# A ring of seven single experts in place of three pairs, the residual kept in DRAM meanwhile, and the first job's rows picked by products

### What is the reference?

```python
def hierarchical_moe(h, ...):               # h = rmsnorm(x, ffn_norm), 512 x 1024
    ...                                     # top group, top 2 of its 8 experts
    hid = silu(einsum('td,edf->tef', t, w1)) * einsum('td,edf->tef', t, w3)   # f = 256
    hid = hid * combine[:, :, None]
    out = einsum('tef,efd->td', hid, w2)
...
x = x + hierarchical_moe(h, ...)
g = sigmoid(rmsnorm(x, ple_norm) @ ple_gate_w)
x = x + g * (p @ ple_up_w)
return rmsnorm(x, final_norm)
```

### What does the change do?

1. The three slots of a pair become a ring of seven slots of one expert. Slot 6 lies where x and half of n2 were. Behind pair n the queue loads experts 2n+7 and 2n+8.
2. x is stored to DRAM before the experts (2 MB) and loaded back behind the gate weights.
3. The first job's rows are not gathered: TensorE multiplies n2 by the selection tile, in two halves. Later jobs gather as before.
4. The loads of `up_raw` and `p_sb` come later, w2 of pairs 1 and 2 earlier. Two of the eight splits of the gate weights no longer stand ahead of the last pair's jobs. TensorE's loop over pairs is unrolled, and it reads pair 0's bounds early.

```diff
+    SLOTS, TURN = 7, 4
...
+    x1_rows = nc.dram_tensor("x1_rows", (T, D), F32).ap().rearrange("(c p) d -> p c d", p=P)
...
-        w13 = [[at(f"w13_{s}{e}", (o + 16 * e) * K, [P, 2, NK, F]) for e in range(2)] for s, o in enumerate((60, 108, 16))]
-        w2 = [at(f"w2_{s}", o * K, [P, 2, FC, D]) for s, o in enumerate((92, 140, 156))]
+        w13 = [at(f"w13_{s}", o * K, [P, 2, NK, F]) for s, o in enumerate((16, 32, 60, 76, 108, 124, 0))]
+        w2 = [at(f"w2_{s}", o * K, [P, FC, D]) for s, o in enumerate((156, 164, 92, 100, 140, 148, 176))]
         sel = at("sel", 48 * K, [P, NC * 2, CAP], F32R)
+        sel_first = at("sel_first", 58 * K, [P, NC * 2, CAP], F32R)
...
-        MID_HIGH, MID_LOW = NPK + 2, NPK + 2
+        MID_HIGH, MID_LOW = NPK, NPK
...
             sp.wait_ge(units_done, U_WOUT)
-            for i in range(4):
-                load(1, i)
+            load_w13(4)
+            load_w13(5)
             sp.wait_ge(merged_done, NB + START)
-            for i in (4, 5):
-                load(2, i)
+            load_w2(0)
+            load_w2(1)
             sp.wait_ge(wout_done, NC)
-            for i in range(4):
-                load(2, i)
+            load_w13(0)
+            load_w13(1)
             sp.wait_ge(lgT_done, 2)
-            for c in range(NC):
-                sp.wait_ge(n2_stored[c], 16)
-            sp.wait_ge(rows_loaded, 16)
-            for i in (4, 5):
-                load(0, i)
-            for i in (4, 5):
-                load(1, i)
-            sp.dma_start(up_raw[:], ple_up).then_inc(up_loaded, 16)
-            sp.dma_start(p_sb[:], A["p"][0, 0].rearrange("(c p) n -> p c n", p=P)).then_inc(p_loaded, 16)
+            sp.wait_ge(n2_stored, 16 * NC)
+            for n in range(2, SLOTS - 1):
+                load_w2(n)
+            sp.wait_ge(x1_half, 2 * NC)
+            sp.dma_start(x1_rows, x[:]).then_inc(x1_stored, 16)
+            sp.wait_ge(gT_ready, 2)
+            load_w2(SLOTS - 1)
+            sp.wait_ge(x1_stored, 16)
+            load_w13(SLOTS - 1)
             sp.wait_ge(jobs_ready, 1)
...
-            for pair in range(3, PAIRS):
-                load_pair(pair, end_of(pair - 3))
+            for pair in range(PAIRS - 3):
+                units = range(2 * pair + SLOTS, min(2 * pair + SLOTS + 2, E))
+                end = end_of(pair)
+                sp.wait_ge(up_done, end)
+                for n in units:
+                    load_w13(n)
+                sp.wait_ge(down1_done, end)
+                for n in units:
+                    load_w2(n)
+                if pair == PAIRS - 7:
+                    sp.dma_start(p_sb[:], A["p"][0, 0].rearrange("(c p) n -> p c n", p=P)).then_inc(p_loaded, 16)
 
             end = end_of(PAIRS - 3)
             sp.wait_ge(up_done, end)
             sp.wait_ge(down1_done, end)
+            sp.dma_start(up_raw[:], ple_up).then_inc(up_loaded, 16)
             for q in range(4):
                 sp.dma_start(gate_raw[:, 2 * q:2 * q + 2, :], ple_gate[:, 2 * q:2 * q + 2, :]).then_inc(gate_loaded[q], 16)
+            sp.dma_start(x[:], x1_rows).then_inc(x_back, 16)
...
             def experts():
-                pair_1, pair_2 = pair_of(1), pair_of(2)
-                select(1, pair_1)
-                dve.wait_ge(idx_summed, 2)
+                select(1, pair_of(1))
+                dve.wait_ge(n2_stored, 16 * NC)
+                evacuate_picked(0)
+                pair_2 = pair_of(2)
+                indices(1)
                 select(2, pair_2)
-                indices(1)
-                evacuate_gathered(0)
+                evacuate_picked(1)
                 indices(2)
                 select(3, pair_of(3))
...
+                dve.wait_ge(x_back, 16)
                 add_experts(0)
...
+            def pick_rows(h):
+
+                for k in range(4 * h, 4 * h + 4):
+                    for c in range(NC):
+                        last = mm(bank[1 + h][:, (k % 4) * P:(k % 4 + 1) * P], n2[:, c, k, :],
+                                  sel_first[:, 2 * c:2 * c + 2, :].rearrange("p e n -> p (e n)").bitcast(F32),
+                                  start=(c == 0), stop=(c == NC - 1))
+                last.then_inc(rows_picked, 1)
...
             index_sums(0)
-            keep_clock(5)
+            pick_rows(0)
+            pe.wait_ge(jobs_ready, 1)
+            first_bounds = bounds_of(0)
             index_sums(1)
-            transpose_rows(0)
-            keep_clock(1)
+            pick_rows(1)
             index_sums(2)
-            pe.wait_ge(jobs_ready, 1)
...
-            with pe.Fori(0, PAIRS // 3 - 1) as h:
-                for s in range(3):
-                    pair_jobs(s, h * 3 + s, h)
-            pair_jobs(0, PAIRS - 4, PAIRS // 3 - 1)
-            pair_jobs(1, PAIRS - 3, PAIRS // 3 - 1)
+            for pair in range(PAIRS - 2):
+                pair_jobs(pair)
             pe.wait_ge(p_loaded, 16)
             transpose_p(0)
```

More of the change, by code:

```diff
@@ L128, in hybrid_block_program @@
         job_cmp = at("job_cmp", 50 * K, [P, JOBS, PAIRS])
-        rows_sb = at("rows_sb", 172 * K, [P, NK, P])
+        rows_sb = at("rows_sb", 188 * K, [P, NK, P])
         gT = at("gT", 184 * K, [P, NK, P])
@@ L187, in hybrid_block_program @@
         up_hi = at("up_hi", 156 * K, [P, NPK, D], F32R)
-        p_sb = at("p_sb", 188 * K, [P, NC, PLE])
+        p_sb = at("p_sb", 172 * K, [P, NC, PLE])
         fn_b = at("fn_b", 140 * K, [P, D])
@@ L234, in hybrid_block_program @@
         lgT_done, lgT_ready = sem("lgT_done"), sem("lgT_ready")
-        n2_stored = [sem(f"n2_stored{c}") for c in range(NC)]
+        n2_stored, rows_picked = sem("n2_stored"), sem("rows_picked")
         squares2, std2_ready, n2_ready, x1_T, h2T_ready, router_done = (sem(n) for n in [
@@ L241, in hybrid_block_program @@
         masks_ready, pos_done, jobs_ready = sem("masks_ready"), sem("pos_done"), sem("jobs_ready")
-        w13_loaded, w2_loaded = ([sem(f"{n}_loaded{s}") for s in range(3)] for n in ("w13", "w2"))
+        w13_loaded, w2_loaded = ([sem(f"{n}_loaded{s}") for s in range(TURN)] for n in ("w13", "w2"))
+        x1_stored, x_back = sem("x1_stored"), sem("x_back")
         sel_ready, idx_summed, rows_cleared, rows_loaded, rows_T, gT_ready, up_done, silu_done, hid_ready, hidT_done, hidT_ready = (sem(n) for n in [
@@ L276, in hybrid_block_program, with expert_of, load_w13, load_w2 @@
         ROOTS_OF = [None, 0, 2, 3]
-        LAST_SLOT = (PAIRS - 1) % 3
         N_PLE = NPK + NK
-        MID_HIGH, MID_LOW = NPK + 2, NPK + 2
+        MID_HIGH, MID_LOW = NPK, NPK
         @block.sync
         def _(sp):
[L283 to L293, removed]
+            def expert_of(n):
+                pair = n // 2
+                return (pair % NG) * EG + 2 * (pair // NG) + n % 2
+            def load_w13(n):
+                for m in range(2):
+                    src = A[("expert_w1", "expert_w3")[m]][0, expert_of(n)].rearrange("(p k) f -> p k f", k=NK)
+                    sp.dma_start(w13[n % SLOTS][:, m, :, :], src).then_inc(w13_loaded[n // 2 % TURN], 16)
+            def load_w2(n):
+                src = A["expert_w2"][0, expert_of(n)].rearrange("(c p) n -> p c n", p=P)
+                sp.dma_start(w2[n % SLOTS][:], src).then_inc(w2_loaded[n // 2 % TURN], 16)
             def load_par(name, loaded):
@@ L329, in _ @@
                 if n == U_WOUT + 1:
-                    for i in range(4):
-                        load(0, i)
-            def load_pair(pair, free):
-                sp.wait_ge(up_done, free)
-                for i in range(4):
-                    load(pair, i)
-                sp.wait_ge(down1_done, free)
-                for i in (4, 5):
-                    load(pair, i)
+                    load_w13(2)
+                    load_w13(3)
             sp.wait_ge(units_done, U_WOUT)
-            for i in range(4):
-                load(1, i)
+            load_w13(4)
+            load_w13(5)
             sp.wait_ge(merged_done, NB + START)
-            for i in (4, 5):
-                load(2, i)
+            load_w2(0)
+            load_w2(1)
             sp.wait_ge(wout_done, NC)
-            for i in range(4):
-                load(2, i)
+            load_w13(0)
+            load_w13(1)
             sp.wait_ge(lgT_done, 2)
-            for c in range(NC):
-                sp.wait_ge(n2_stored[c], 16)
-            sp.wait_ge(rows_loaded, 16)
-            for i in (4, 5):
-                load(0, i)
-            for i in (4, 5):
-                load(1, i)
-            sp.dma_start(up_raw[:], ple_up).then_inc(up_loaded, 16)
-            sp.dma_start(p_sb[:], A["p"][0, 0].rearrange("(c p) n -> p c n", p=P)).then_inc(p_loaded, 16)
+            sp.wait_ge(n2_stored, 16 * NC)
[7 more added lines that the diff above has]
+            load_w13(SLOTS - 1)
             sp.wait_ge(jobs_ready, 1)
@@ L468, in gather @@
                                         bounds_check=last_token, oob_is_err=False).then_inc(rows_loaded, 16)
```

(80 more changed lines are left out.)

### Where does the old version spend its time?

How to read it: one execution, slowest core, us unless ns; L and a number is a source line. 1 busy time by engine, 2 the same in 40 slices (tenths; PEclk the granted TensorE clock), 3 DMA queues, 4 the chain that set the end, 5 groups by cost and what they waited for, 6 DMA issues and landing times.

```text
span 694.6 us, 9577 instructions
## 1 busy us (share of the span) xinstructions
PE 655.7 (94%) x3063; PEld 433.0 (62%) x3064; DVE 347.8 (50%) x647; ACT 295.4 (43%) x413; POOL 86.0 (12%) x141
## 2 busy tenths in 40 slices
PE   5999999999999999999978999999997789998995
PEld 4788778787787878788743444444433333436884
DVE  5543674655747557563676333243331312367744
ACT  7432649485584856752211222122220211136554
POOL 2000010110101101030001111221111101120000
PEclk9999999999999999999999999999998989999998
DMA  9523232333333332838569599999999999956111
GB/s 310 141 74 111 69 107 73 88 92 89 91 90 91 91 91 91 331 102 326 220 235 347 215 415 415 415 418 415 417 418 416 416 418 415 392 216 223 65 54 67
DMA packets 76740, 157.52 MB, mean 227 GB/s; under 512 B 6859, under 2 KB 49491, under 8 KB 68528
## 3 DMA queue, kind: packets, MB, share of 16 engines
q1 hardware_dynamic: 70016, 145.82, 55.9%
q0 software_dynamic: 6128, 9.35, 4.1%
q10 hardware_dynamic: 576, 2.10, 0.7%
HBM read 155.41 MB, written 14.16 MB: 244 GB/s over the span
## 4 chain that ended last, share of the span: by engine, by line
PE 83%; DMA 7%; DVE 4%; SPq 2%; issue 1%; ACT 1%; DVEq 0%
PE bank L1282 17%; PE bank L1284 17%; PE bank L1283 17%; PE bank L1458 16%; PE bank L1474 8%; DMA w<-in_expert_w_dram 4%; DMA gate_raw<-in_ple_gate_w_dram 3%; PE bank L1439 2%; PE bank L1332 1%; PE bank L1338 1%; PE bank L1465 1%; PE bank L1430 1%; SPq L289 1%; DVE gate_lo L1125 1%; DMA x_res<-in_x_dram 1%
## 5 line engine op out<-in xcount | busy, mean ns | idle before, releaser
L1458 PE MATMUL bank<-w,gT 128*64 128x512 f32 x608 | 141.0, 617 | 12.5 <-DMA w<-in_expert_w_dram 10.8
L1282 PE MATMUL bank<-hT_hi,w_hi 128*128 128x512 f32 x320 | 126.3, 395 | 0.0
L1284 PE MATMUL bank<-hT_hi,w_lo 128*128 128x512 f32 x320 | 124.7, 390 | 0.0
L1283 PE MATMUL bank<-hT_lo,w_hi 128*128 128x512 f32 x320 | 124.5, 389 | 0.0
L1458 PEld LDWEIGHTS bank<-w,gT 128*64 128x64 f32 x608 | 49.5, 142 | 99.4 <-issue 91.1
L831 DVE TENSOR_TENSOR w_lo<-raw,w_hi 128x1024 fp32r<-128x1024 f32 x56 | 68.5, 1231 | 44.4 <-ACT w_hi L587 28.5
L1109 DVE TENSOR_TENSOR hid<-sil,bank 128x256 f32<-128x256 f32 x19 | 8.0, 421 | 132.9 <-ACT sil L679 132.9
L1282 PEld LDWEIGHTS bank<-hT_hi,w_hi 128*128 128x128 f32 x320 | 60.1, 188 | 18.0 <-issue 5.3
L1474 PE MATMUL bank<-w,hidT 128*64 128x512 f32 x304 | 69.4, 597 | 0.0
L1284 PEld LDWEIGHTS bank<-hT_hi,w_lo 128*128 128x128 f32 x320 | 60.1, 188 | 12.8
L1283 PEld LDWEIGHTS bank<-hT_lo,w_hi 128*128 128x128 f32 x320 | 60.1, 188 | 12.0
(11 more groups left out here) (268 smaller groups left out, 1006.3 us busy)
## 6 DMA issues: line engine op xcount, KB each, us to landing
w<-in_expert_w_dram SPq DMA_DIRECT2D x96, 1024.0 KB, 17.8
raw<-in_w_in_dram SPq DMA_DIRECT2D x48, 512.0 KB, 3.8
raw<-in_w_out_dram SPq DMA_DIRECT2D x8, 512.0 KB, 4.5
gate_raw<-in_ple_gate_w_dram SPq DMA_DIRECT2D x4, 1024.0 KB, 21.0
yg<-y_rows SPq DMA_DIRECT2D x6, 512.0 KB, 7.9
x_res<-in_x_dram SPq DMA_DIRECT2D x4, 512.0 KB, 5.1
n_rows<-n ACTq DMA_DIRECT2D x4, 512.0 KB, 6.1
out_dram<-o_sb SPq DMA_DIRECT2D x3, 512.0 KB, 2.6
```

What stands on the lines that cost most here:

```text
L1282: mm(dst, hi_s, hi_m, start=start, stop=False)
L1283: mm(dst, hi_s, lo_m, start=False, stop=False)
L1284: return mm(dst, lo_s, hi_m, start=False, stop=stop)
L1458: last = mm(bank[0][rows[e], :], gT[:, k, rows[e]], w13[s][e][:, :, k, :], start=(k == 0), stop=(k == NK - 1))
```

### How long did it take before?

| what | value |
|---|---|
| median of 3 runs | 697.46 us (697.40 to 698.24) |
| profiled execution | 696.33 us, span 694.6 us |
| TensorE busy | 655.7 us, 94% of the span |
| VectorE, ScalarE, GpSimd busy | 50%, 43%, 12% |
| chain that ended last | PE 83%, DMA 7%, DVE 4% |
| first expert job starts, last one ends | 368.63 us, 625.99 us |
| an undisturbed job, start to start | 12.41 us |
| transfer rate in the slices from 400 to 590 us | 415 to 418 GB/s |
| weight transfers, issue to landing | 17.8 us (median of 96, 1 MB each) |

### What was predicted before the run?

The prediction took weight arrival to set the middle of the expert stage, where TensorE and transfers are nearly matched. Its terms, 6.3 + 0.5 + 1.0 - 0.8 = 7.0 us faster, gave 690.5 us, range 686.0 to 695.5.

### Faster or slower?

The kernel needs nearly the same time, 0.29% less.

| | before | changed |
|---|---|---|
| median | 697.50 us | 695.02 us |
| profiled execution, span | 694.6 us | 693.0 us |
| first expert job starts | 368.63 us | 368.77 us |
| up products of pair 0's second (last) job end | 389.83 us | 391.87 us |
| job 14 starts | 558.09 us | 554.21 us |

The ratio is 0.9971, with a 95% interval of 0.9959 to 0.9984: faster by 0.3%, 2.5 us. Jobs are numbered from 0 to 18; pair 0 has jobs 0 and 1.

A forecast was written before the change was run, and what follows sets the result against it.

The forecast's parts named there:

- Room at the head for 5.2 MB: Transfer engines, 360 to 400 us: 12.6 us unused, enough for the seventh expert (7.6 us) and the residual's store (5.0 us).
- The seventh expert moves arrival forward by 7.6 us less 1.3 us for p: Middle of the expert stage: weight arrival at 558 us comes 6.3 us earlier, p's later load being counted against it.
- 0.5 us gained at the head: Head: products replacing the gather and transposes, and bounds read earlier, save up to 1.1 us of issue; 0.5 us counted.
- 1.0 us from less low clock: Job after the last weight wait: 9.75 us instead of 6.87 at the lower clock; 1.0 of those 2.9 us counted back.
- These three together, 7.8 us: Forecast gains ahead of the end: 6.3 us from arrival, 0.5 us at the head, 1.0 us from the clock.
- 0.8 us lost at the end: End: the 1.6 us wait for hid goes, but two gate splits behind the last job add 2.4 us; net 0.8 lost.
- The return of x could hold the first addition: Strongest way to slower: residual's 4.2 MB delay head weights and block the first addition, 5 us each, about 700 us; slower 0.06.

### Why was the prediction right in its direction and too high in its gain?

It forecast 690.5 us, 7.0 us faster, in a range of 686.0 to 695.5. The kernel came to 695.02 us, 2.5 us faster. The direction was right; the size was not, and the range held the time only at its edge. Below, jobs are numbered from 0 to 18, and pair 0 is jobs 0 and 1. "Half clock" is 1.2 GHz instead of 2.4.

**The main cause of the measured outcome.** The seventh expert, loaded while the transfer engines were idle at the head, is what makes the kernel faster: with a ring of six and x kept on chip the kernel took 703.16 us, 1.0081 of the kernel before on its chip, where the changed one has 0.9971 and 0.9981. That is 7 to 8 us more. What kept the gain at 2.5 us is mainly the order of the last loads. The w1 and w3 of the last expert stood behind a w2 that is needed later: TensorE waited 2.3 us for them and then lost 1.7 us at half clock. Behind them, at 613.9 us, landed the up weights, which the old kernel had loaded at the head, while their splits stand ahead of the last job's silu and hid. This second hold cost the changed kernel only 0.3 us, but it was ready to take the place of the first. With both loads put ahead of the last two w2, all bytes the same, the kernel took 691.43 us, beside 695.52 us of the changed kernel on the same chip: 4.1 us.

Point by point:

- *Room at the head for 5.2 MB.* Right: the DMA share in 360:380 rose from 0.81 to 1.00, and the engines were idle again ahead of the end of pair 0.
- *The seventh expert moves arrival forward by 7.6 us less 1.3 us for p.* Both prices were right where nothing else is mixed in. In the saturated queue a load lands at a fixed time behind the end of pair 0: the up weights 222.0 us in the changed kernel, 229.3 us with six experts (7.3 us more), 220.6 us with the load of p at the head (1.4 us less). But the whole row starts with the end of pair 0, and this came 2.0 us later than before (391.87 instead of 389.83 us). So 4.3 us were left, and job 14 starts 3.9 us earlier.
- *0.5 us gained at the head.* Wrong sign. The picking products left the first job's start where it was (368.77 instead of 368.63 us). VectorE reached the first exponentials of the expert weights at 375.25 instead of 373.40 us, so ScalarE's table load and silu came late and hid made TensorE wait 2.0 us. Job 0 thus took 16.0 us instead of 14.1 (both have one stretch at half clock, 1.7 us). Gathering the rows again, with the loads now issued ahead of the gather, was no way out: the first job started another 2.9 us later.
- *1.0 us from less low clock.* The job behind the last wait, job 14, had taken 9.75 us; it now takes 7.09, so 2.7 us came back. (The 6.87 us that the forecast set beside it are a part of a job: whole ones take 7.04 to 7.09.) The half clock moved rather than went: before, it fell into jobs 12 and 14 (9.39 and 9.75 us), now into job 13 (9.59), whose successor gets its weights only at 554.2 us anyway, and into the last job (8.78 instead of 7.09), which I had not counted.
- *These three together, 7.8 us.* At the start of job 17 TensorE was 6.5 us ahead (592.19 instead of 598.73 us): 3.9 us at the start of job 14 and 2.7 us in it. The sum was near the truth, in part by luck, as arrival was priced too high and the clock too low.
- *0.8 us lost at the end.* This is the step that failed: it measured 4.9 us. There were a new wait of 2.3 us for the last w1 and w3 and 1.7 us at half clock behind it; 1.3 us came back at hid; and 2.1 us went behind the last job, where two more gate splits stand ahead of ScalarE's copies of the up products and TensorE's wait for these grew from 0.9 to 2.9 us. The new wait was left out of the forecast. I had taken the last wait for weights before (at 558 us) as the last place where arrival counts, since the old kernel had 3.2 us to spare in front of the last job: its w1 and w3 landed at 608.7 us. In the changed kernel they land at 607.6 us, only 1.1 us earlier, as w2 of expert 30 now stands ahead of them; the load behind them, the last w2, came 4.3 us earlier (610.8 instead of 615.1 us). TensorE, 6.5 us earlier, ran into them.
- *The return of x could hold the first addition.* It cost nothing that a median shows: with the up weights ahead of the last w2, the kernel took 693.02 us where x was filled with zeros instead of loaded, beside 691.43 us with the load. With w2 of expert 30 put behind the last w1 and w3 it took 697.80 us without the load and 698.30 us with it.

The steps add up to 1.6 us, 6.5 less 4.9, which is what the two profiled executions differ by (694.6 and 693.0 us). The medians differ by 2.5 us; the rest is scatter between executions.

What the queue does agrees with the Trainium skill, "DMA: Bandwidth & Descriptors", section "Queues, rings and completion order": each of the engines takes its part of a queue in ring order. Here the last loads landed in their order of issue, at 607.6, 610.8, 613.9 and 616.4 us. The page adds that completion as a whole is not in order of issue. The trace agrees: the 16 parts of the up load were done one by one from 600.6 to 613.9 us, and the first part of the gate load issued behind it at 603.1 us. A load has landed when the last engine has done its part.

Taking away a single hold brought nothing. With w2 of expert 30 put behind the last w1 and w3, the last job started 3.0 us earlier, but TensorE waited 4.4 us for hid behind the splits of the up weights and lost 1.6 us to half clock, and the kernel took 698.30 us, 1.0016 of the kernel before. With the up splits put behind the job as well it ended at 618.6 instead of 622.3 us, but the splits were then in the way of what follows, and the kernel took 699.17 us (1.0029). What stays open is the share of the low clock in each median: the traces show one execution each, and the end of pair 0 alone lay between 390.1 and 392.5 us in seven profiled kernels with the same head.

### What carries over to other kernels?

Where a queue of loads runs saturated to the end of a stage, price a change by the landing of each of the last loads and by what stands behind each of them, on every engine, not by the last wait that the old profile shows: work that was 3 us from waiting is next. A load that leaves an idle stretch for the queue's end must be placed by when it is first read; here the order of the last loads alone was worth more than the whole change had brought (4.1 beside 2.5 us). But take away all holds of a place at once: with one of the two gone the kernel was slower. And what starts such a stretch of loads (here the end of the first pair) moves all of it, so 2 us lost there are lost everywhere behind.

### What did the runs show of the hardware?

- In the saturated stretch the landing of a load repeats within 0.3 us relative to the start of the stretch, in six kernels with the same bytes ahead (221.9 to 222.2 us), whatever TensorE waited for in between. With the up weights two loads further ahead it was 216.2 and 217.1 us. A load of 1 MB took 22.1 us from issue to landing there, and 4.8 us in the quiet queue at 342 us.
- The engines that share a load finish their parts far apart at the end of the stretch: those of the 1 MB of up weights from 600.6 to 613.9 us.
- TensorE's clock was granted at 1.2 GHz behind waits of 2.3 to 5.1 us: before the change the job behind 5.1 us took 9.75 us; in the changed kernel the job at 538.55 us (wait 4.6 us) took 9.59 us and the one at 607.73 us (wait 2.3 us) 8.78 us, against 7.07 us at 2.4 GHz. In the kernel with w2 of expert 30 later one wait of 4.4 us had the same effect on the down products (5.23 instead of 3.65 us). It does not follow every wait: behind about 2 us for the first hid, job 0's down products took 5.35 us in the changed kernel and 3.65 us in the one with w2 of expert 30 later and x not loaded back.
- An indirect gather of the first job's rows took 8.3 us to its first use where 4 MB of weights had been issued ahead of it, and 4.6 us where they came behind.
